# Hybrid decoder block: more row dots beside the expert picking, and gathers of V rows four ahead

### Which function is being tuned?

```python
q = (hf @ w_query).reshape(T, 8, 2, 128)
sc = einsum('thpd,hpkd->thpk', q, sub_keys)
sv, si = top_k(sc, 16)                       # two halves, 8 heads
cand = sv[:, :, 0, :, None] + sv[:, :, 1, None, :]
cv, ci = top_k(cand.reshape(T, 8, 256), 16)
experts = i1 * 128 + i2                      # 128 of 16384 for each token
gates = softmax(cv, axis=-1)
u = take(w_u, ec, axis=0)                    # (token, expert, 1024)
a = gelu(einsum('cd,ced->ce', hc, u)) * gc
vv = take(w_v, ec, axis=0)
out = einsum('ce,ced->cd', a, vv)
```

### What was edited?

A picked tile now carries 16 dots instead of 8, and a gate step 2 instead of 3; the total stays 256. In the picking, GpSimd issues two gathers in each block instead of two in each of a tile's last four blocks. In the outputs, the gathers read their indices straight from the kept expert table rather than from a copy of 16 columns made each turn, with the wait for the last row of the turn dropped; four rows are gathered ahead and then two a block, and GpSimd's sixteen turns are written out instead of looped. TensorE takes the first group of V block by block (four token tiles, then the last two) instead of waiting for all four blocks.

```diff
-    PICK_DOTS, GATE_DOTS, REST_DOTS = 8, 3, (4, 4)
+    PICK_DOTS, GATE_DOTS, REST_DOTS = 16, 2, (4, 4)
...
-                        if b >= 4 and not (isinstance(it, int) and it == 0):
-                            gather((it - 1) * TURN_DOTS[2] + GRING, 2, s * PICK_DOTS + 2 * (b - 4))
+                        if not (isinstance(it, int) and it == 0):
+                            gather((it - 1) * TURN_DOTS[2] + GRING, 2, s * PICK_DOTS + 2 * b)
...
+    AHEAD = 4
...
+            def gather(q_):
+                behind(pool, g_added, q_ - VRING + 1)
+                nc.gpsimd.indirect_dma_start(g_row[:, q_ % VRING, :], None, dram["w_v"][0],
+                                             bass.IndirectOffsetOnAxis(expert[:, q_:q_ + 1], 0)) \
+                    .then_inc(g_in[q_ % VRING], 16)
             def turn(it):
-                nc.gpsimd.tensor_copy(row_idx[:, :], expert[:, bass.ds(it * GBATCH, GBATCH)]).then_inc(idx_copied, 1)
...
-                    if k == 0:
-                        pool.wait_ge(idx_copied, it + 1)
-                    for j in rows_of(k):
-                        behind(pool, g_added, it * GBATCH + (j - VRING + 1))
-                        pool.sem_inc(freed, 1)
-                        nc.gpsimd.indirect_dma_start(g_row[:, j % VRING, :], None, dram["w_v"][0],
-                                                     bass.IndirectOffsetOnAxis(row_idx[:, j:j + 1], 0)) \
-                            .then_inc(g_in[j % VRING], 16)
-                pool.wait_ge(g_in[VRING - 1], it * (16 * GBATCH // VRING) + 16 * GBATCH // VRING)
-            turns(pool, N_TURN, turn)
+                    for q_ in range(n * DOTS + AHEAD, min((n + 1) * DOTS + AHEAD, GQ)):
+                        gather(q_)
+            for q_ in range(AHEAD):
+                gather(q_)
+            for it in range(N_TURN):
+                turn(it)
...
             def turn(it):
                 for par in range(2):
                     g = it * 2 + par
+                    if isinstance(it, int) and it == 0 and par == 0:
+                        for tiles in (range(4), range(4, TT - GT)):
+                            for b in range(NB):
+                                pe.wait_ge(alo_made, b + 1)
+                                pe.wait_ge(vlo_made, b + 1)
+                                for t in tiles:
+                                    block_of(g, par, t, b)
+                        continue
                     pe.wait_ge(alo_made, g * NB + NB)
                     pe.wait_ge(vlo_made, g * NB + NB)
```

More of the change, by code:

```diff
@@ L1855, in peer_outputs @@
         a_hi, a_lo = sb("xa_hi", [P, 2, NB, TD], F16), sb("xa_lo", [P, 2, NB, TD], F16)
-        row_idx = sb("gv_idx", [P, GBATCH], U32)
         g_row = sb("gv_row", [P, VRING, D])
@@ L1862, in peer_outputs @@
             sem(f"xo_{n}") for n in ("gated", "ahi", "alo", "vhi", "vlo", "mixed", "added"))
-        idx_copied, g_added, freed = sem("gv_idxc"), sem("gv_added"), sem("gv_freed")
+        g_added = sem("gv_added")
         v_taken = sem("xo_vtaken")
@@ L1958, in _, with block_of @@
         def _(pe):
+            def block_of(g, par, t, b):
+                tile = par * (TT - GT) + t
+                rows = slice(t * P, (t + 1) * P)
+                if b == 0:
+                    behind(pe, added, g * BANKS + 2 * t - 6)
+                for a, v, first, last in ((a_hi, v_hi, b == 0, False), (a_hi, v_lo, False, False),
+                                          (a_lo, v_hi, False, b == NB - 1)):
+                    for half in range(2):
+                        mm = nc.tensor.matmul(out[2 * (tile % 4) + half][:, :], a[:, par, b, rows],
+                                              v[:, par, b, half * BANK:(half + 1) * BANK],
+                                              start=first, stop=last)
+                        if last:
+                            mm.then_inc(mixed, 1)
             def turn(it):
```

### What does the profiler show before the change?

One profiled execution on the slowest core, in us unless ns is written; L12 is line 12 of the kernel. 1 busy time (PEld: TensorE's weight loads), 2 busy tenths in 40 slices (PEclk: granted clock), 3 DMA queues, 4 the chain that ended last, 5 costly groups with the idle time before them and its releaser, 6 DMA issues. The chain is left out here.

```text
span 3502.0 us, 48774 instructions
## 1 busy us (share of the span) xinstructions
PE 3072.7 (88%) x16720; PEld 1700.1 (49%) x16720; DVE 2292.1 (65%) x4018; ACT 1202.9 (34%) x1614; POOL 1656.1 (47%) x1008
## 2 busy tenths in 40 slices
PE   8679897978897999999998988839999889899997
PEld 3335555854344666665565655414444333334443
DVE  0514443437115678787998986658878777878888
ACT  1112222332113434444665664223333323333332
POOL 0310000002001344435666655768788878878783
PEclk9788998579898999999999999979999999999999
DMA  9221322021324455655998989888788877878785
GB/s 367 74 80 44 80 53 66 16 87 67 96 84 137 132 187 185 206 176 197 327 331 309 334 309 346 307 272 272 251 266 274 275 252 250 279 247 282 254 277 193
DMA packets 345493, 721.64 MB, mean 206 GB/s; under 512 B 31056, under 2 KB 177872, under 8 KB 339088
## 3 DMA queue, kind: packets, MB, share of 16 engines
q1 hardware_dynamic: 265840, 431.38, 35.8%
q0 software_dynamic: 79520, 288.53, 25.5%
HBM read 588.62 MB, written 131.20 MB: 206 GB/s over the span
## 5 line engine op out<-in xcount | busy, mean ns | idle before, releaser
L1381 PE MATMUL x_s<-h_hi,xu_hi 128*128 128x384 f16 x2048 | 673.8, 329 | 28.1 <-issue 17.8
L1382 PE MATMUL x_s<-h_lo,xu_hi 128*128 128x384 f16 x2048 | 673.4, 329 | 0.0
L1383 PE MATMUL x_s<-h_hi,xu_lo 128*128 128x384 f16 x2048 | 673.3, 329 | 0.0
L1974 PE MATMUL xo<-xv_hi,xa_hi 128*128 128x512 f16 x1536 | 470.4, 389 | 149.5 <-DVE xa_lo L2001 137.2
L2008 DVE SCALAR_TENSOR_TENSOR y_ffn<-gv_row,g_coef,y_ffn 128x1024 f32<-128x1024 f32 x256 | 477.0, 1863 | 186.8 <-DMA gv_row<-in_w_v,gv_idx 178.1
L1564 POOL TENSOR_TENSOR xu_lo<-xu_scaled,xu_hi 128x1024 f16<-128x1024 f32 x128 | 308.2, 2408 | 477.5 <-ACT xu_scaled L1478 477.2
L1636 DVE CUSTOM_DVE_ANT_0 g_junk<-g_row,h_rows 128x1024 f32<-128x1024 f32 x256 | 379.6, 1496 | 181.0 <-DMA g_row<-in_w_u,g_idx 177.5
L1974 PE MATMUL xo<-xv_lo,xa_hi 128*128 128x512 f16 x1536 | 469.0, 388 | 0.0
L1974 PE MATMUL xo<-xv_hi,xa_lo 128*128 128x512 f16 x1536 | 468.1, 387 | 0.0
L1586 POOL DMA_INDIRECT g_row<-in_w_u,g_idx x256 | 329.6, 1287 | 108.2 <-issue 53.6
L1920 POOL DMA_INDIRECT gv_row<-in_w_v,gv_idx x256 | 335.7, 1311 | 58.7 <-issue 52.9
(11 more groups left out here) (248 smaller groups left out, 4536.9 us busy)
## 6 DMA issues: line engine op xcount, KB each, us to landing
xu_raw<-in_w_u_turned SPq DMA_DIRECT2D x128, 512.0 KB, 6.1
xv_raw<-in_w_v SPq DMA_DIRECT2D x128, 512.0 KB, 6.3
acts<-x_act SPq DMA_DIRECT2D x128, 384.0 KB, 4.8
gates<-x_arena SPq DMA_DIRECT2D x48, 1024.0 KB, 9.1
xv_gate<-gates SPq DMA_DIRECT2D x64, 768.0 KB, 7.9
xv_act<-acts SPq DMA_DIRECT2D x128, 384.0 KB, 7.5
w_ada_ring<-in_w_ada SPq DMA_DIRECT2D x12, 2048.0 KB, 9.9
wq_raw<-in_w_query SPq DMA_DIRECT2D x16, 512.0 KB, 4.0
```

The source lines that it names most:

```text
L1381: nc.tensor.matmul(score[s][half][:, :], u_hi[:, s, c, :], h_hi[:, c, cols], start=(c == 0), stop=False)
L1382: nc.tensor.matmul(score[s][half][:, :], u_hi[:, s, c, :], h_lo[:, c, cols], start=False, stop=False)
L1383: mm = nc.tensor.matmul(score[s][half][:, :], u_lo[:, s, c, :], h_hi[:, c, cols], start=False, stop=(c == KD - 1))
L1974: mm = nc.tensor.matmul(out[2 * (tile % 4) + half][:, :], a[:, par, b, rows], v[:, par, b, half * BANK:(half + 1) * BANK], start=first, st ...
```

### What were the times without the change?

| | |
|---|---|
| median of three runs | 3467.03 us (3455.15 to 3502.91) |
| profiled execution | 3503.11 us, span 3502.0 us |
| TensorE matmul busy | 3072.7 us (88%) |
| VectorE busy | 2292.1 us (65%) |
| GpSimd busy | 1656.1 us (47%) |
| ScalarE busy | 1202.9 us (34%) |
| mean DMA rate | 206 GB/s |

### What was expected?

Limits by stage: VectorE in picking, TensorE in gate building and, nearly, in the outputs. 3467 + 55 (picking) - 26 (gate building) - 90 (outputs with first group) = 3406 us, 3340 to 3460 for 8 in 10.

### Faster or slower?

The edit saved 3.6% of the run time.

The changed kernel takes 3354.18 us (median; 3347.99 to 3356.86) against 3477.51 us for the kernel before in the same comparison: a ratio of 0.9641, 95% interval 0.9567 to 0.9714. It is faster, by about 3.6%; the forecast was 3406 us. The profiled executions of the kernel before and of the kernel of experiment 4 were slow ones (1095.1 and 1098.0 us ahead of the first GELU), so their stages are compared and not their spans.

What follows compares the result with a forecast made beforehand.

Steps and rivals of the forecast that it cites:

- Outputs: Output stage: rows four ahead and the expert table end late low halves and last-row waits, -85 us; -90 with first group.
- The engine that sets the pace after: Outputs: GpSimd busy for 7.1 us a block and TensorE for 8.0, so TensorE becomes the limit, nearly.
- The wait at each turn's end: Outputs: GpSimd waits for its last row before each turn's index copy; ending it was part of the -85 us.
- The first group block by block: Start of the outputs: ends part of a 50.7 us wait, but the second group comes no sooner; -5 us.
- Picking: Six dot-carrying tiles: VectorE becomes the limit at 65 us, plus 8 us waiting, 73 us a tile; +55 us.
- Gate building: 48 gate steps: one dot less leaves TensorE alone to set about 10.3 us a step instead of 10.9; -26 us.
- The way to the other side: GpSimd, stuck on picking dots, delays low halves: 85 us a tile (+125), outputs give only 50 us; about 3515 us.

Runs made afterwards that it cites:

- experiment 4: The changed kernel with a wait for the last issued row put at the end of each GpSimd turn: 3408.15 us, ratio 0.9747 to the kernel before.

### Why the forecast had the direction of every stage right and the gain too small

The forecast was 3406 us, a gain of 61, with 3340 to 3460 us around it, and it put 0.42 on a gain of over 2% and 0.5 on less; the kernel took 3354 us, and the gain was 123 us against the kernel before in the same comparison, 111 us of it in the three stages. The direction of all three stages was right. What it left out in each is that TensorE's busy time moves too.

The main cause of the gain is that the rows of V are asked for at least one block before VectorE needs them. In the kernel before, VectorE stood behind rows requested in the same block (178 us of waiting), its own instructions took longer, and so it came late to the low half of the activations, which TensorE needs. With no row ahead but everything else of the change in place, the outputs took 1195.0 us, as long as before (1197.5), and the kernel 3467.6 us, 0.9981 of before (0.9935 to 1.0026). With two rows ahead they took 1074.3 us and with four 1077.3.

- **Outputs, forecast -90 us, measured -120.** The mechanism was named rightly (VectorE stands behind rows just asked for), and so was the size of what it costs TensorE in waiting: TensorE stood still for 164 us of the stage before and for 70 after, 94 less. The term that was missing is TensorE's own busy time, taken as fixed at 0.223 us a matmul. The same 4608 matmuls took 1033 us before and 1007 after, at a granted clock of 0.94 and then 0.97. The forecast also did not see that VectorE's low half was stretched: 1.68 us on average before, 0.99 after, 88 us of VectorE's time over the stage.
- **The engine that sets the pace after.** The forecast said TensorE, nearly. The chain that ended last says GpSimd, 25% of the span against TensorE's 1%; but TensorE is busy for 97% of the outputs' main part, so the two are close.
- **The wait at each turn's end, given as a second source of the outputs' gain.** Alone it was worth nothing: with no row ahead and that wait out, the outputs took as long as before. Put back into the changed kernel it cost 32 us (1109.4 against 1077.3). It is a cost only once the rows are early.
- **The first group block by block, forecast -5 us.** It gave 0: with TensorE waiting for the whole first group, the outputs took the same 1077.3 us, though TensorE started 25 us later. The reason given, that the second group comes no sooner, holds: its last low half was done 82 to 83 us behind the last GELU either way.
- **Picking, forecast +55 us, measured +69.** That VectorE would come to limit this stage, wait for its ring of four and hold GpSimd was right: GpSimd waited 123 us for dots, and TensorE stood still for 58 us against 3.5 before, which is 54 us more. The other 16 us are TensorE's busy time again, at a granted clock of 0.95 instead of 1.00. Inside that sum two sizes were off against each other: a dot took 1.34 us and not 1.5, and in the tiles that carry dots VectorE stood still for about 16 us a tile (92 us from 1203 to 1652 us) where 8 were allowed. That the 54 us come out so near the forecast is in part luck. VectorE's time is also not the only limit: with the dots cut to a quarter of their columns the stage still took 565 us against 525 before, so less than half of the lengthening is the dots' own time.
- **Gate building, forecast -26 us, measured -60.** This stage missed most in proportion. The forecast took the step to fall from 10.9 us to TensorE's pace of 10.3; it fell to 463 / 48 = 9.6 us with TensorE busy for 99% of it. The step before was VectorE's: 471.1 us busy and 43.8 waiting for rows in 523 us. A dot less a step took the row waits away with the dot's own time, and TensorE's idle time went down from 50 to 4 us; its busy time fell by 14 us at a granted clock of 1.00 instead of 0.98.
- **The way to the other side, a picking tile of 85 us and 50 us in the outputs.** GpSimd did keep low halves from TensorE, but a tile came to about 77 us (the 65.7 of before and a sixth of the 69), and the outputs gave 120 us.

The errors in the dots nearly cancel: moving them was forecast to cost 29 us net and cost about 10 by the stages. The changed outputs with the dots left where they were took 3334.6 to 3391.1 us, on both sides of the whole change's 3348.0 to 3356.9.

### What carries over to other kernels?

Where an in-order engine consumes a gathered row ahead of something that the bottleneck waits for, ask for the row at least one consumption period ahead, and compare the latency with the period (here rows of the kernel before landed 4.2 to 9.8 us after their request, 6.2 in the median, and a block of the changed kernel takes 7.9 us): that distance is worth all of the gain, more depth nothing. Price work moved onto a busy stage by more than its duration: a short ring, fed by a queue that also carries the bottleneck's work, is the likely reason why the dots here cost more than twice their own time (69 us against about 30). Price time in which TensorE stands still above its length too: where 94 us of it went, 26 us of busy time went with it. A wait or an early start is worth only what the slowest loop leaves of it, so the same wait can be worth 0 in one kernel and 32 us in the next.

### What did the runs show of the hardware that was not expected?

An instruction of VectorE can last four times as long when it meets GpSimd. One block of the kernel before, in order of time on VectorE (start, length):

```profile
2762.15 3.84 DVE L2001 SCALAR_TENSOR_TENSOR xa_lo<-xv_act,xa_hi 128x768 f16<-128x768 f32 x1
```

and on GpSimd:

```profile
2761.27 2.13 POOL L1906 TENSOR_TENSOR xv_lo<-xv_scaled,xv_hi 128x1024 f16<-128x1024 f32 x1
2763.36 1.80 POOL L1912 TENSOR_TENSOR xv_act<-xv_act,xv_gate 128x768 f32<-128x768 f32 x1
2765.32 1.52 POOL L1920 DMA_INDIRECT gv_row<-in_w_v,gv_idx  x1 [0.16 <-issue]
```

The low half starts while GpSimd is in the first of two tensor operations, and ends at 2765.99 us, 0.83 us after the second has ended (2763.36 + 1.80 = 2765.16). In the changed kernel the same instruction begins when GpSimd issues gathers. On VectorE:

```profile
2762.86 0.96 DVE L2012 SCALAR_TENSOR_TENSOR xa_lo<-xv_act,xa_hi 128x768 f16<-128x768 f32 x1 [0.79 <-ACT xa_hi L1940]
```

and on GpSimd:

```profile
2762.11 0.98 POOL L1900 DMA_INDIRECT gv_row<-in_w_v,g_expert  x1 [0.16 <-issue]
2763.39 1.23 POOL L1900 DMA_INDIRECT gv_row<-in_w_v,g_expert  x1 [0.30 <-issue]
```

It takes 0.96 us. The whole stage agrees. Of the 128 low halves of the kernel before, 57 start while GpSimd is in one of its two tensor operations, and take 1.09 to 3.85 us, 2.59 on average; the other 71 all take 0.94 to 0.96 us. In the changed kernel 3 start so, and the other 125 take 0.95 to 0.96 us. So the order in time of two engines, which the rows ahead shifted, set the duration of an instruction that no one had touched: 1.68 us on average before, 0.99 after. The Trainium skill, page "SBUF — State Buffer", section "Who interferes with whom", states that a VectorE instruction with two inputs in SBUF contends with a GpSimd instruction that reads SBUF; these rows agree (3.84 against 0.96 us), and they show the wait lasting through two GpSimd operations that follow on each other. Part of the cost moved to the other side: GpSimd's gating took 290.4 us in the kernel before and 324.6 in the changed one, while issuing the rows of V fell from 335.7 to 284.8 us.

The part of the 120 us that comes from this stretching, apart from the waits for rows, was not separated: both came back together when no row was ahead (1.52 us a low half, 166 us of waits). What the runs show is that the two come and go together with the distance between a row's request and its use.
